# Where the first inverse product of the begun tile stands in a step of the gated-delta stage

**Trace summary.** The page is one execution under the profiler, slowest core; times in us unless marked ns, Lnnn a source line. Parts: engine busy times, 40 slices in busy tenths (PEclk is TensorE's granted clock), DMA queues, the critical chain, the costliest instruction groups (busy, mean ns, idle before and its releaser), DMA issues.

```text
span 1599.7 us, 29996 instructions; the slowest of 8 cores (1588.9 to 1599.7 us)
## 1 busy us (share of the span) xinstructions
PE 1429.8 (89%) x9435; PEld 837.7 (52%) x9480; DVE 1006.6 (63%) x1804; ACT 793.2 (50%) x1943; POOL 302.5 (19%) x300
## 2 busy tenths in 40 slices
PE   3989878878885799999989999998999999999997
PEld 2658545556553355555545555544555544554543
DVE  3887648877885377887842323334677665665668
ACT  3786646657664588888851332334421321320345
POOL 2322254555542000000002112212001000100000
PEclk9997789989997899999989999999999999999999
DMA  8600221131117112423495112209904214314125
GB/s 161 174 1 2 44 28 28 41 54 28 28 41 109 43 43 65 106 54 80 86 188 121 36 60 79 66 18 181 248 14 61 38 21 53 47 20 53 21 37 201
DMA packets 94291, 111.31 MB, mean 70 GB/s; under 512 B 6382, under 2 KB 77550, under 8 KB 94070
## 3 DMA queue, kind: packets, MB, share of 16 engines
q0 software_dynamic: 44768, 37.28, 17.3%
q1 hardware_dynamic: 47556, 71.27, 15.2%
q10 hardware_dynamic: 1816, 0.85, 0.2%
HBM read 115.62 MB, written 31.04 MB: 92 GB/s over the span
## 4 chain that ended last, share of the span: by engine, by line
PE 56%; DVE 4%; issue 3%; ACT 2%; DMA 1%; DVEq 0%; POOL 0%; ACTq 0%; POOLq 0%; SPq 0%
PE pb L115 55%; DMA wsl<-w_ffn_in 1%; PE pb L118 1%; DVE Sb L132 1%; DVE gtmp L124 1%; ACT L121 1%; DVE khT L124 1%; ACT fE L121 0%; DVE obT L124 0%; DVE cvf L132 0%; ACT jk L121 0%; ACT obT L121 0%; DVE xr L124 0%; ACT eNB L121 0%; DVE kt L124 0%
## 5 line engine op out<-in xcount | busy, mean ns | idle before, releaser
L115 PE MATMUL pb<-hT,wsl 128*128 128x416 bf16 (+3 forms) x2336 | 413.1, 339 | 9.9 <-DMA wsl<-w_ffn_in 5.1
L115 PEld LDWEIGHTS pb<-hT,wsl 128*128 128x128 bf16 x2336 | 230.8, 101 | 181.9 <-issue 20.1
L121 ACT ACTIVATE preF<-pb 128x416 f32<-128x416 f32 x110 | 56.4, 522 | 277.5 <-PE pb L115 277.5
L115 PE MATMUL pb<-wsl,aT 128*128 128x512 bf16 (+1 forms) x733 | 161.5, 379 | 1.8 <-DVE aT L124 0.8
L124 DVE TENSOR_TENSOR x<-x,pb 128x512 f32<-128x512 f32 (+1 forms) x136 | 93.3, 686 | 55.9 <-PE pb L115 54.4
L115 PEld LDWEIGHTS pb<-wsl,aT 128*128 128x128 bf16 (+1 forms) x748 | 72.2, 98 | 90.6 <-issue 5.1
L124 DVE TENSOR_TENSOR aT<-gu,pb 128x416 bf16<-128x416 bf16 x110 | 61.9, 585 | 89.1 <-PE pb L115 53.0
L132 DVE SCALAR_TENSOR_TENSOR cv<-pb,pq,cv 128x384 f32<-128x384 f32 (+4 forms) x216 | 107.0, 564 | 15.1 <-ACT cv L121 15.1
L132 DVE SCALAR_TENSOR_TENSOR cvf<-preF,pw,cvf 128x2064 f32<-128x2064 f32 x44 | 104.2, 2368 | 4.6
L115 PE MATMUL pb<-hT,wfl 128*128 128x416 bf16 x320 | 75.3, 387 | 9.8 <-PEq L768 5.6
L124 DVE TENSOR_TENSOR sB<-pb,sB 128x416 f32<-128x416 f32 x40 | 23.6, 590 | 80.6 <-ACT sB L121 80.6
(11 more groups left out here) (330 smaller groups left out, 2820.2 us busy)
## 6 DMA issues: line engine op xcount, KB each, us to landing
wsl<-w_ffn_in POOLq DMA_DIRECT2D x22, 512.0 KB, 7.6
xst<-xp SPq DMA_DIRECT2D x16, 512.0 KB, 13.0
Sg<-sg SPq DMA_DIRECT2D x16, 512.0 KB, 6.1
ng_s<-Sgn SPq DMA_DIRECT2D x16, 512.0 KB, 5.0
x1d<-xr SPq DMA_DIRECT2D x16, 512.0 KB, 5.5
x<-x1d SPq DMA_DIRECT2D x16, 512.0 KB, 18.1
xr<-xp SPq DMA_DIRECT2D x15, 512.0 KB, 4.8
y_p<-preF SPq DMA_DIRECT2D x15, 512.0 KB, 2.7
```

The source lines that it names most:

```text
L115: return pe.matmul(out, lhsT=lhsT, rhs=rhs, start=first, stop=last)
L121: return act.activation(out=out, in_=in_, func=func, **kw)
```

**Timings so far.**

| | before |
|---|---|
| time, median of 3 executions | 1604.88 us (1601.7 to 1806.37) |
| the profiled execution: its time | 1601.23 us |
| the profiled execution: span of the slowest core | 1599.7 us |
| TensorE matmul busy, whole kernel | 1429.8 us, 89% |
| VectorE busy | 1006.6 us, 63% |
| ScalarE busy | 793.2 us, 50% |
| the sums P on VectorE (83 of them) | 55.3 us, 667 ns in the mean |
| first and last use of P in the span | 199.3 us, 495.9 us |
| one full step, from one product of w and S (419.96 us) to the next (437.12 us) | 17.16 us |
| TensorE's waits between 236 and 496 us, five largest kinds | 41.6 us |

**Task.**

```python
def _delta_chunk_step(S, inp):
    q, k, v, g, beta = inp
    ...
    G = jnp.cumsum(g, axis=-1)
    decay = jnp.exp(jnp.where(causal, G[..., :, None] - G[..., None, :], -jnp.inf))
    kb = k * beta[..., None]
    M = jnp.where(strict, jnp.einsum('bhid,bhjd->bhij', kb, k) * decay, 0.0)
    T = lax.linalg.triangular_solve(eye + M, eye, left_side=True, lower=True)
    u = jnp.einsum('bhij,bhje->bhie', T, v * beta[..., None])
    w = jnp.einsum('bhij,bhjd->bhid', T, kb * jnp.exp(G)[..., None])
    v_new = u - jnp.einsum('bhcd,bhde->bhce', w, S)
    attn = jnp.einsum('bhid,bhjd->bhij', q, k) * decay
    o = (jnp.einsum('bhcd,bhde->bhce', q * jnp.exp(G)[..., None], S)
         + jnp.einsum('bhij,bhje->bhie', attn, v_new))
    gl = G[..., -1]
    S = (S * jnp.exp(gl)[..., None, None]
         + jnp.einsum('bhcd,bhce->bhde', k * jnp.exp(gl[..., None] - G)[..., None], v_new))
    return S, o
```

**Change tried.** On TensorE `pe_inverse(Q, 0)` moves from the first half of the step to behind the decode product, thus behind `pe_uw(U)`; `pe_square(Q, 2)` goes ahead of `pe_inverse(Q, 1)`; the transposes of A0 (`pe_trA`) come ahead of `pe_inverse(Q, 1)` instead of after the last one; `pe_kv(U)` comes ahead of `pe_square(U, 4)`. ScalarE copies A of level 4 ahead of eG, and the bf16 copy of the state (`act_Sbf`) after the norm and B0. VectorE's sums and copies are put in the matching order. The waits on PSUM bank 4 are changed to fit the new order.

```diff
             if k == 0:
                 pe.wait_ge(g_P0, t + 1)
-                if t >= 2:
-                    pe.wait_ge(d_PB, hi(t - 1, 3))
-                elif t:
-                    pe.wait_ge(d_PA, 3)
+                if t:
+                    pe.wait_ge(a_u, t)
             elif k < 4:
                 pe.wait_ge(d_PA, lo(t, k - 1))
-                if k == 1 and t:
-                    pe.wait_ge(a_u, t)
             else:
                 pe.wait_ge(d_PB, hi(t, 3))
-                if t < 16:
-                    pe.wait_ge(d_PA, lo(t + 1, 0))
...
-                pe.wait_ge(d_PA, lo(1, 0))
+                pe.wait_ge(d_PA, lo(0, 2))
...
+                if fin_:
+                    pe_kv(U)
                 if deep:
                     pe_square(U, 4)
-                if inv:
-                    pe_inverse(Q, 0)
-                if fin_:
-                    pe_kv(U)
                 if rec:
                     pe_kvo(R)
...
                 if dec:
                     pe_dec_ks(b)
                 if inv:
+                    pe_inverse(Q, 0)
+                    pe_square(Q, 2)
+                if first:
+                    pe_trA(F)
+                if inv:
                     pe_inverse(Q, 1)
-                    pe_square(Q, 2)
                 pe_fill(step, 2)
                 if inv:
                     pe_inverse(Q, 2)
-                if first:
-                    pe_trA(F)
                 if dec:
                     pe_dec_bc(b)
...
+                if deep:
+                    act_A(U, 4)
                 if first:
                     act_eG(F)
-                if deep:
-                    act_A(U, 4)
                 if fin_:
                     act_vk(U)
...
                 if rec:
                     act_sumsq_o(R)
-                    act_Sbf(R)
                 if inv:
                     act_A(Q, 2)
                 if rec:
                     act_norm_o(R)
                 if first:
                     act_B0(F)
+                if rec:
+                    act_Sbf(R)
                 act_fill(step, 2)
...
                 if first:
                     dve_tm(F)
-                if inv:
-                    dve_P(Q, 0)
                 if fin_:
                     dve_kd(U)
+                if deep:
+                    dve_P(U, 4)
+                if inv:
+                    dve_B(Q, 1)
                 if rec:
                     dve_S(R)
                 if R == 16:
                     dve_dec_output()
-                if deep:
-                    dve_P(U, 4)
-                if inv:
-                    dve_B(Q, 1)
                 if fin_:
                     dve_wT(U)
+                if inv:
+                    dve_P(Q, 0)
+                if first:
+                    dve_A0(F)
+                if inv:
+                    dve_P(Q, 1)
                 if dec:
                     dve_dec_err(b)
                 if rec:
                     dve_oq(R)
                 if inv:
-                    dve_P(Q, 1)
-                if first:
-                    dve_A0(F)
+                    dve_P(Q, 2)
                 if rec:
                     dve_on(R)
-                if inv:
-                    dve_P(Q, 2)
                 if dec:
                     dve_dec_dt(b)
```

**Forecast.** It took TensorE's in-order waits in the gated-delta stage, about 300 of 1600 us, as what the change could affect. 1604.9 - 10 (first halves) + 14 (second halves) gave about 1608 us, 8 times in 10 within 1594 to 1621.

**Outcome.** New time over old: 1.0129, so slower.

The changed kernel is slower: 1.0129 times the time before, with a 95% interval from 1.0076 to 1.0182, about 1.0129 x 1604.9 = 1626 us. The four executions of its first timing have a median of 1721.2 us, because some of them had the cores of one die at a lower clock throughout; the ratio leaves those out.

What follows compares the result with a forecast made beforehand.

Steps and rivals of the forecast that it cites:

- The first half of a step gets shorter, by 0.63 us.: Delta stage, before the u and w products: A evicted before eG, vb no longer held up; gain 16 x 0.63 = 10 us.
- A0 is exposed on TensorE by 1.2 us.: Second half of a step: A0's transposes stand ahead of work that covered A0; 1.2 us TensorE idle against two waits replaced.
- ddiag ends when its product should start.: Second half of a step: decode error follows the second sum, so ddiag (1.04 us, GpSimd) ends only as its product should start.
- From the u and w products to the next step 8.2 us against 7.3.: Second half of each delta step, up to the next step's first product: 16 x 0.9 = 14 us lost.
- The rival at 1638 us: Delta stage: decode error/ddiag and norm/B0/Sbf chains both lengthen each step 2 us beyond the gain; slower by over 2%: 0.06.
- The step that failed: Delta stage sum: per-step gain 0.63 us and loss 0.9 us, each multiplied by sixteen steps, giving about 1608 us.
- Within 2%: Whole kernel: time stays within 2% of the kernel before, chance 0.91; likeliest 1608 us, hardly any change.

**Why the prediction was wrong.**

The main cause of the measured loss, 21.0 us of the delta stage, is in two parts. In most of the steps 0 to 6 TensorE's clock falls to 1.2 GHz for about half of the step. With 8 matmuls that nobody reads added ahead of the u and w products the clock stayed up (17.6 us a step instead of 20.4) and the stage was 12.5 us shorter, although it had more to do. And new waits stand in the second half of each step: the transposes of A0 wait for A0 by 1.1 to 1.5 us, and the decode row's error now stands behind the second sum P, so that where the clock is full TensorE waits 0.90 us for ddiag at the end of the step. With the error (and the small sum of the norm) put ahead of that sum as well, the stage was another 13.5 us shorter, and the kernel 0.9977 of the time before, where the change had made it 1.0129.

The two parts are not independent. With the error moved alone the stage was 17.1 us shorter, and with the transposes put back alone 18.5 us, partly because each let the clock of steps 1 to 5 rise from 0.80 in the mean to 0.88. An estimate from steps at the full clock divides the loss: seven early steps at 0.9 us, seven later ones at 0.5 us and 1.0 us more in step 10 (its wait for Sbf) make about 10 us for the waits, which leaves about 10 us for the clock.

Point by point:

- *The first half of a step gets shorter, by 0.63 us.* Right in mechanism: A and vb come sooner, and in a late step the u and w products start 0.8 us earlier. In the one early step that ran at the full clock they start only 0.3 us earlier (9.65 us into the step against 9.91).
- *A0 is exposed on TensorE by 1.2 us.* Right: 1.31 us in a late step. With the transposes put back behind the third inverse product alone, a late step took 16.68 us instead of 17.64.
- *ddiag ends when its product should start.* Right in mechanism, too small: TensorE stands idle for 0.90 us until it ends. The second sum waits 0.91 us for its product first, and only then do the error and ddiag follow. With the error moved ahead alone, a late step took 17.03 us.
- *From the u and w products to the next step 8.2 us against 7.3.* It is 8.6 against 7.2. The net loss of a step at the full clock was forecast as 0.27 us, 4 us over 16 steps; it is 0.5 us in late steps, and 0.9 us in an early step at the full clock (18.06 us against 17.2; step 1 on six of the eight cores). This term was mis-sized too, about 10 us by the estimate above against 4; with it alone the time would have been near 1615 us, inside the range.
- *The rival at 1638 us: two chains lengthen each step by 2 us, one through the decode error and ddiag, one through the norm, B0 and Sbf.* The first does hold the end of a step, but for 0.90 us. The second does not, by 0.41 us in a late step; it costs a wait for Sbf of 0.36 to 0.93 us in one step of the stage.
- *The step that failed: the sum had no term for the clock.* It priced every piece as in one late step, all of it at 2.4 GHz, and multiplied by 16. Steps 0 to 6 are another kind: without the projection block the wait ahead of the u and w products is not covered, and from step 1 on it stands at 1.8 to 2.1 us where the same step of the kernel before had three waits of 0.5 to 1.2. In their place the runs showed steps of 20.4 us at a granted clock of 0.75 against 18.06 us at the full clock, and steps 0 to 6 hold 14.8 of the 21.0 us. The trace of the kernel before had a sign of it: its steps 2 to 6 on core 6 were granted 0.81 to 0.90 of the clock and the late ones all of it (the clock row of the page shows it only faintly, with 998 in the slices from 240 to 360 us and 999 behind). The time, about 1626 us, lies above the range for that reason.
- *Within 2%.* That held, and the direction too, but for a loss more than five times as large as forecast (1626 - 1605 = 21 us against 3 to 4).

The Trainium skill, "TensorE: Matmul & The Clock Gate", section "A second HAM failure mode: psum-queue depth-cycling", tells of a kernel whose short idle times between groups of matmuls made the clock swing between its two levels. This case agrees: no wait of steps 1 to 5 was longer than 2.12 us, and in each of them the clock of core 6 went down and up once.

Not settled is what decides whether the clock falls in an early step. With the decode error moved alone, the same steps of the same program, with the same wait of 1.76 to 2.12 us ahead of the u and w products, ran at the full clock on two cores (16.97 us) and at 0.75 on three (20.4 us). So the long wait alone does not decide it. Work added ahead of the transposes of A0, in place of ahead of the u and w products, lifted the clock of most early steps to 0.83 only, but it was 6 matmuls there and 8 here. Both the place and the amount of the work may count; a rule is not shown.

**What to carry to other kernels.**

When an engine's small waits are merged into one long one, look at the granted clock of that stretch, not only at the sum of the waits: here the sum grew by 6.5 us and the stage by 21.0, and filling the one long wait with work that nobody reads gave 12.5 us back. Price a step of a software pipeline in each of its kinds, here those with and those without a projection block, before multiplying by the number of steps. And when sums are reordered on an engine, follow each tiny operation behind them (three of 0.15 to 0.17 us here) to the engine that waits at its end: one such order cost 13.5 us with the long wait filled, and 17.1 us without. Edits of one pipeline overlap, so measure each alone and together before giving each its share.

**What the runs showed of the hardware.**

- With the decode error moved ahead, steps 1 to 5 of the same program take 16.97 to 17.33 us at the full clock and 20.4 to 20.8 us when half of the step is granted 1.2 GHz; both occur side by side on different cores in one execution.
- In the changed kernel, once one of the steps 1 to 5 stood at 0.75, all further ones up to step 5 did, on every core (step 6 stood at 0.72 to 0.75 on six cores and at 0.92 on two), and the clock was mostly 1.00 again only in the steps with a projection block at that place. With the decode error moved ahead, three cores recovered by themselves after one or two such steps.
- Adding 8 matmuls that nobody reads to each of seven steps shortened the stage from 295.9 to 283.4 us in the mean of the cores (the kernel from 1.0129 to 1.0071 of the time before, with overlapping intervals); TensorE's busy time in such a step fell from 17.19 to 14.59 us.
- The shortest falls of the clock were nearly free in most steps of the kernel before: 17.14 us a step at 1.00, 17.20 to 17.25 at 0.90. Longer ones were not: 18.8 us at 0.82.
